# Output stores issued from two engines' queues instead of one, in a one-layer decoder trunk with a 16-expert MoE

## The edit

SP issues only the two stores of t = 1. ACT issues the two stores of t = 0 from its own queue, at the end of `finish`, behind both of its activations, and waits for them at its own end. Each token half has its own `stored` semaphore.

```diff
-        stored = sem("stored")
+        stored = [sem(f"stored{t}") for t in range(TT)]
...
             for c in range(2):
                 cols = slice(c * HALF, (c + 1) * HALF)
-                for t in (1, 0):
-                    sp.wait_ge(out_ready[t], c + 1)
-                    sp.dma_start(out[0, t * P:(t + 1) * P, cols], final[:, t, cols]).then_inc(stored, 16)
-            sp.wait_ge(stored, 16 * 2 * TT)
+                sp.wait_ge(out_ready[1], c + 1)
+                sp.dma_start(out[0, P:SEQ, cols], final[:, 1, cols]).then_inc(stored[1], 16)
+            sp.wait_ge(stored[1], 16 * 2)
...
                     act.activation(final[:, 0, cols], final[:, 0, cols], ACT.Copy, scale=y_x[:, 0:1])\
                         .then_inc(out_ready[0], 1)
+                for c in range(2):
+                    cols = slice(c * HALF, (c + 1) * HALF)
+                    act.wait_ge(out_ready[0], c + 1)
+                    act.dma_start(out[0, 0:P, cols], final[:, 0, cols]).then_inc(stored[0], 16)
+                act.wait_ge(stored[0], 16 * 2)
```

## The computation

```python
D_MODEL = 1024; BATCH = 1; SEQ = 256; DEPTH = 1
N_EXPERTS = 16; TOP_K = 2; D_EXPERT = 512; EPS = 1e-6

def rmsnorm(x, g):
    y = x * rsqrt(mean(x * x, axis=-1, keepdims=True) + EPS)
    return y * g

    merged = (gt[:, :, 0] * (y_a @ w_branch[l, 0])
              + gt[:, :, 1] * (y_b @ w_branch[l, 1])
              + gt[:, :, 2] * (y_c @ w_branch[l, 2]))
    x = x + merged @ w_out[l]
    x = x + grouped_moe(rmsnorm(x, g_ffn[l]), w_router, router_bias,
                        w_exp_gate[l], w_exp_up[l], w_exp_down[l])
    return rmsnorm(x, g_final)          # (1, 256, 1024) fp32
```

## The kernel as it stood

| quantity | value |
|---|---|
| time, median of 3 runs | 535.38 us (534.83 to 535.6) |
| time of the profiled execution | 534.82 us |
| span of the profiled execution | 533.0 us |
| PE busy | 502.8 us (94%) |
| DVE busy | 259.1 us (49%) |
| ACT busy | 198.0 us (37%) |
| written to HBM | 1.05 MB |
| chain that ended last, by engine | PE 79%, DVE 8%, DMA 6%, ACT 3%, issue 2% |

### Its profile

The page is one execution under the profiler, slowest core; times in us unless marked ns, Lnnn a source line. Parts: engine busy times, 40 slices in busy tenths (PEclk is TensorE's granted clock), DMA queues, the critical chain, the costliest instruction groups (busy, mean ns, idle before and its releaser), DMA issues.

```text
span 533.0 us, 7239 instructions
## 1 busy us (share of the span) xinstructions
PE 502.8 (94%) x2886; PEld 339.6 (64%) x2886; DVE 259.1 (49%) x465; ACT 198.0 (37%) x314; POOL 115.0 (22%) x77
## 2 busy tenths in 40 slices
PE   6998999998999999999999988999999999999791
PEld 6986899878987888888888643363336333634240
DVE  2966487688556776852761641221322132214035
ACT  5764543344444667755343520121012100311013
POOL 7632424422233434333533000000000000000000
PEclk9998999999999999999999999999999999999996
DMA  8996444444044444357666979999999999999952
GB/s 295 369 383 243 159 159 159 158 159 158 2 159 158 159 160 166 149 176 248 269 244 256 388 306 370 410 422 405 422 421 422 420 423 421 422 419 420 421 223 84
DMA packets 38431, 149.26 MB, mean 280 GB/s; under 512 B 3548, under 2 KB 6008, under 8 KB 26104
## 3 DMA queue, kind: packets, MB, share of 16 engines
q1 hardware_dynamic: 38248, 148.21, 71.5%
q10 hardware_dynamic: 144, 0.52, 0.3%
HBM read 147.68 MB, written 1.05 MB: 279 GB/s over the span
## 4 chain that ended last, share of the span: by engine, by line
PE 79%; DVE 8%; DMA 6%; ACT 3%; issue 2%; SPq 1%; ACTq 0%; DVEq 0%
PE bank L1196 18%; PE bank L937 10%; PE bank L939 10%; PE bank L938 9%; PE bank L1207 9%; DMA slot<-in_w_exp_up_dram 5%; PE bank L1177 3%; PE bank L929 3%; PE bank L930 3%; PE bank L931 3%; DMA slot<-in_w_in_dram 2%; PE bank L1086 1%; PE bank L1227 1%; PE bank L967 1%; PE bank L1228 1%
## 5 line engine op out<-in xcount | busy, mean ns | idle before, releaser
L418 POOL TENSOR_TENSOR w_lo<-slot,w_hi 128x1024 fp32r<-128x1024 f32 x42 | 103.9, 2473 | 168.9 <-ACT w_hi L621 168.9
L621 ACT ACTIVATE w_hi<-slot 128x1024 fp32r<-128x1024 f32 x84 | 88.3, 1058 | 93.2 <-PE bank L939 63.8
L1196 PE MATMUL bank<-slot,picked 128*64 128x512 f32 x448 | 112.1, 593 | 2.8 <-ACT picked L787 1.9
L418 DVE TENSOR_TENSOR w_lo<-slot,w_hi 128x1024 fp32r<-128x1024 f32 x42 | 59.6, 1422 | 31.8 <-ACT w_hi L621 31.2
L1196 PEld LDWEIGHTS bank<-slot,picked 128*64 128x64 f32 x448 | 36.1, 137 | 57.0 <-issue 54.7
L937 PE MATMUL bank<-w_hi,act_hi 128*128 128x512 f32 x176 | 72.4, 411 | 0.0
L939 PE MATMUL bank<-w_hi,act_lo 128*128 128x512 f32 x176 | 69.3, 394 | 0.0
L938 PE MATMUL bank<-w_lo,act_hi 128*128 128x512 f32 x176 | 69.1, 393 | 0.0
L1207 PE MATMUL bank<-slot,a_t 128*64 128x512 f32 x256 | 56.9, 596 | 0.6 <-ACT a_t L804 0.5
L929 PE MATMUL bank<-act_hi,w_hi 128*128 128x256 f32 x152 | 43.6, 287 | 0.0
L931 PE MATMUL bank<-act_hi,w_lo 128*128 128x256 f32 x152 | 43.0, 283 | 0.0
(11 more groups left out here) (280 smaller groups left out, 748.7 us busy)
## 6 DMA issues: line engine op xcount, KB each, us to landing
slot<-in_w_exp_gate_dram SPq DMA_DIRECT2D x32, 1024.0 KB, 13.6
slot<-in_w_exp_down_dram SPq DMA_DIRECT2D x32, 1024.0 KB, 18.6
slot<-in_w_in_dram SPq DMA_DIRECT2D x13, 2048.0 KB, 8.2
slot<-in_w_exp_up_dram SPq DMA_DIRECT2D x24, 1024.0 KB, 14.6
slot_half<-in_w_exp_up_dram SPq DMA_DIRECT2D x8, 1024.0 KB, 18.4
slot<-in_w_branch_dram SPq DMA_DIRECT2D x3, 2048.0 KB, 8.1
slot<-in_w_mem_kv_dram SPq DMA_DIRECT2D x2, 2048.0 KB, 8.1
slot<-in_w_out_dram SPq DMA_DIRECT2D x2, 2048.0 KB, 8.0
```

The lines of the kernel that those rows point to most:

```text
L418: eng.tensor_tensor(w_lo[g % 4][:, :].rearrange(as_, n=width), src, w_hi[g % 4][:, :].bitcast(F32).rearrange(as_, n=width), ALU.subtract)\
L621: act.activation(w_hi[g % 4][:, :].rearrange(as_, n=width), src, ACT.Copy).then_inc(hi_ready, 1)
L1196: last = pe.matmul(b[e * SLOTS:(e + 1) * SLOTS, :], picked[:, k, s0 + e * SLOTS:s0 + (e + 1) * SLOTS], ws[e][:, j, :], start=(k == 0), sto ...
```

## A guess before measuring

The prediction took the final stores to be bound by data: 1.05 MB at 380 GB/s, ending at 531.1 us against about 531.3 before. That 0.2 us less gave 535.2 us, between 534.5 and 535.9.

## On the chip

Change in run time: +0.51%.

| kernel | time, median | runs |
|---|---|---|
| before | 535.43 us (534.34 to 536.35) | 6 |
| after | 537.83 us (537.21 to 538.81) | 6 |

The ratio of after to before is 1.0051, with a 95% interval of 1.0031 to 1.0070: slower by 0.5%, 2.4 us by the medians. The profiled execution of the changed kernel took 537.57 us; its span is 535.7 us, beside 533.0 us before.

The account below looks back on a forecast made before the run.

Parts of the forecast that it names:

- Nothing ahead of the stores was to move: Kernel's end: DVE and ACT still deliver their final pieces from 526.80 and 526.91 us, the last finished near 528.2 us.
- the issuing was to end earlier: Store issue at the end: SP and ACT issue two each, the last issue some 0.4 to 0.5 us earlier.
- the amount of data bounds the stores: Final stores: held up by data, not issues; 1.05 MB at 380 GB/s takes 2.75 us, from 528.35 to 531.1 us.
- a dip to 205 GB/s: DMA rate during the final stores: the ramp and this one dip cost the 0.2 us that the change would gain.
- The forecast gave the stores 0.2 us: Final stores: of the half microsecond saved in issuing, 0.2 us reach the end, 0.04% of the time.
- A last store that lands 1.5 us later: ACT's stores: slow first store or queues in each other's way, giving 536.9 us; slower by over 0.2% had chance 0.06.
- ACT's first store was to leave behind ACT's second activation: ACT's queue at the end: its two stores issued at about 528.3 and 528.7 us, SP's first at 527.6 us.
- now waits for its own stores, beside SP, which adds nothing in series: ACT's end: its wait for its own stores runs beside SP's and adds nothing in series.

## Review

### Why the prediction was wrong

The forecast was 535.2 us, 0.2 us less than before, with a range up to 535.9. Measured were 537.83 us, 2.4 us more than the 535.43 us of before.

**What held.** Nothing ahead of the stores was to move, and the issuing was to end earlier, while the amount of data bounds the stores. So it came in the main: 1.05 MB went out at the same rate, a dip to 205 GB/s vanished, and from the first issue to the last landing it took 4.7 us instead of 5.0. The forecast gave the stores 0.2 us, these two traces 0.3 us; over all profiled kernels it was 4.9 to 5.2 us with one queue and 4.5 to 4.7 us with two. A last store that lands 1.5 us later, the forecast's main risk, did not appear.

**A reading that was off, without weight for the time.** ACT's first store was to leave behind ACT's second activation, 0.7 us after SP's first. It left 0.08 us after it, while that activation still ran, and ACT's last one 0.7 us after it instead of 1.1.

**What failed.** The step that ACT "now waits for its own stores, beside SP, which adds nothing in series". The wait is parallel to SP's, but what follows it is not the same. SP's wait is the last thing in a straight program, and 0.2 us behind it SP is at its drain. ACT's wait stands inside an If, and behind it comes the jump over the Else. Before, ACT made that jump at 526.9 us, 5.7 us before the last store landed, so its price could not be seen. After, it is made at 532.9 us, takes 2.5 us, and the kernel ends 0.3 us behind it. The forecast put what follows ACT's wait at nothing.

**The main cause of the loss is this jump, which the wait for the stores has moved to the end of the kernel.** Four runs isolate it. With ACT's two stores kept and its wait handed to SP the kernel took 535.84 us, ratio 0.9989 (0.9975 to 1.0004). With ACT's wait moved out of the If, behind the jump, it took 535.88 us, ratio 0.9994 (0.9981 to 1.0006). With all stores back on SP and only a wait for them added inside ACT's If it took 537.97 us, ratio 1.0034 (1.0016 to 1.0053). A wait in that same place for ACT's own activations, which ends before any store has landed, left the time within 0.3% of before, and the jump of 2.7 us was over 1.9 us ahead of SP. The second queue is thus cleared, and so are ACT as the one who waits and a wait in that place as such; it is the wait for the last event together with the jump behind it. In the first two of these kernels the jump is made at 530.1 and 529.7 us, while the stores are under way, and takes 4.4 and 4.3 us, so that ACT is still the last, 0.7 and 1.5 us behind SP's drain: the jump is mostly hidden there, not gone.

**The jump's own length is the other half.** It took 0.4 to 0.5 us in the kernel before, in two profiles, and 2.5 us in the changed one. Had it stayed at 0.5 us, ACT would have reached its drain at 533.4 us, and the end of the span would have been about 2 us earlier. The length hangs on the code that is jumped over, though none of it runs: without the loop in ACT's Else the changed kernel took 535.63 us and the jump 0.4 us; with only the final norm at the end of the Else gone, by a count of the built program 118 instructions from branch to target instead of 131, it took 535.29 us and the jump 0.5 us. Their ratios to before, 0.9987 (0.9970 to 1.0003) and 0.9994 (0.9980 to 1.0008), fit the 0.2 us of gain that was forecast for the stores, though they can't tell it from none. And two small activations added to the kernel before, with no wait, lengthened the jump to 2.9 us.

In the changed kernel a packet of 0.01 MB of instructions moves at 533.8 us, between branch and drain; in the kernel before no data at all moves from 526.9 to 527.7 us, and ACT is at its drain at 527.4. The same division runs through all ten profiles: in the four with a short jump no instruction packet starts between ACT's jump and its drain, in the six with a long one at least one does. DVE, which leaves an If of its own over an Else, has its drain 2.8 to 3.1 us behind its jump in every one of the ten, before included (526.8 to 529.6 us), and an instruction packet starts 1.0 to 1.3 us behind that jump each time. That the engine waits for the packet is what these records fit; the packets are listed without the engine they belong to, and the fetching was not switched off by itself, so this stays an inference. The Trainium skill, "Runtime: NRT & Kernel Launch", section "Instruction fetch mechanics", says that a taken branch whose target is not in the loaded window of the instruction stream stalls until the page has been fetched. The runs agree in that a few instructions more or less turn 0.5 us into 2.5 us and back, and that the packet comes with the long jumps alone.

**What stays open.** The kernel before and those with only a wait added have the same number of instructions in ACT's program by a count of the built program, 129 from branch to target, yet the jump took 0.5 us in the first and 2.7 and 2.5 us in the others. In those two, and in the changed kernel, the wait is carried by the branch itself. That alone does not make a jump long: the two kernels with a shortened Else have it too, and jump in 0.4 to 0.5 us. Whether a wait on a branch takes up room of its own in the loaded code, or lengthens the jump in another way, was not tried. Without a wait the step lies between 129 instructions (short) and 130 (long, with the two added activations); with the wait between 118 (short) and 129 (long). Whether the distance decides or the place of the target in the program was not separated.

**The 0.6 us ahead of the stores** is not the change's. In the profile of after the first store leaves at 528.2 us and not 527.6, but in the other kernels profiled here that point lies anywhere from 527.0 to 529.1, and the two extremes both issue from ACT's queue. From the first store to the end of the span it is 5.4 us before, 7.5 us after, 7.8 us with the wait alone, and 5.3 to 5.8 us in all others.

### What to carry to other kernels

When work or a wait is moved to another engine, follow that engine's program to its very end, and look for branches behind the new place: the event that ends last should be waited for by an engine that has nothing but its drain behind it. Compare the last drain of each engine in the two traces first; one line of it showed here what 0.5% hung on. The length of code that never runs can count, so a branch near the end is best made while other engines still work. A short jump in one trace is no promise for the next edit: here two added activations were enough to make it long.

### What the runs showed of the hardware

- ACT's jump over 15 to 131 instructions took either 0.4 to 0.5 us (before, the short Else, the Else without its final norm) or 2.5 to 2.9 us (after, the wait alone, the wait for the own activations, the two added activations). Two activations added to the kernel before (130 instructions to the target instead of 129), or 13 instructions taken out of the changed one (118 instead of 131), went from one to the other.
- DVE's jump out of its If came 2.8 to 3.1 us before its drain in all ten profiles, hidden behind the stores (526.8 to 529.6 us in the kernel before).
- In the two kernels in which ACT has issued its stores and waits for none of them ahead of the jump, the jump took 4.4 us (530.1 to 534.5 us) and 4.3 us (529.7 to 534.0 us), with the stores moving at some 380 GB/s; an instruction packet starts only 2.8 us behind the jump, when the stores' data is nearly through. Moving stores alone don't explain it: with all stores on SP and ACT waiting for its own activations, ACT jumped at 528.5 us, the stores moved from 528.6 us on, a packet started 0.9 us behind the jump, and the jump took 2.7 us. What makes the difference (ACT's own stores, or how much is queued at that time) was not tested.
- Two queues moved the 1.05 MB of output at no higher rate than one, but the last store landed a little sooner after the first issue: 4.7 us against 5.0 us in the two main traces, 4.5 to 4.7 against 4.9 to 5.2 us over all ten. In the medians of the kernels this doesn't stand clear of the noise.
